# One layer kernel: five weight matrices stored in DRAM panel by panel instead of row by row

**Trace summary.** How to read it: one execution, slowest core, us unless ns; L and a number is a source line. 1 busy time by engine, 2 the same in 40 slices (tenths; PEclk the granted TensorE clock), 3 DMA queues, 4 the chain that set the end, 5 groups by cost and what they waited for, 6 DMA issues and landing times.

```text
span 3748.5 us, 30238 instructions
## 1 busy us (share of the span) xinstructions
PE 3282.9 (88%) x11390; PEld 2132.4 (57%) x11390; DVE 2441.7 (65%) x3688; ACT 368.1 (10%) x817; POOL 1341.7 (36%) x1003
## 2 busy tenths in 40 slices
PE   3798888899988789499999999999799998989980
PEld 3743333376654688356888888888444443434430
DVE  5537999935761349868998754444655655656669
ACT  0112222202221100201000000000000000000000
POOL 0004666601000013212228888887322323333333
PEclk9899989996559999799999999999899999999995
DMA  9632222248635778677999999999999999999995
GB/s 283 217 115 89 68 67 90 68 135 275 219 103 179 265 268 305 238 260 306 399 420 378 383 379 375 383 373 364 415 419 416 419 416 417 420 417 419 419 419 225
DMA packets 377937, 1108.41 MB, mean 296 GB/s; under 512 B 62865, under 2 KB 264129, under 8 KB 272449
## 3 DMA queue, kind: packets, MB, share of 16 engines
q0 software_dynamic: 119872, 574.80, 39.7%
q1 hardware_dynamic: 257920, 531.68, 39.1%
HBM read 1068.48 MB, written 37.93 MB: 295 GB/s over the span
## 4 chain that ended last, share of the span: by engine, by line
DMA 28%; POOL 13%; PE 12%; DVE 10%; issue 4%; ACT 0%; DVEq 0%; PEldq 0%; POOLq 0%
DMA resid<-in_expert_v,picks 13%; DMA region_b<-in_expert_v,picks 11%; POOL gmat L1415 9%; PE ps L1251 6%; PE ps L1278 5%; DMA region_b<-in_expert_u,picks 3%; POOL region_b L1408 3%; DVE region_b L1599 3%; DVE area L1616 2%; DMA wring<-in_w_qp 1%; POOL wring L1408 1%; DVE small L1476 1%; POOL resid L1408 1%; PE ps L1235 0%; DMA resid<-in_expert_u,picks 0%
## 5 line engine op out<-in xcount | busy, mean ns | idle before, releaser
L1300 PE MATMUL ps<-area,wring 128*128 128x256 f32 x4096 | 884.3, 380 | 0.6 <-ACT resid L1351 0.6
L1300 PEld LDWEIGHTS ps<-area,wring 128*128 128x128 f32 x4096 | 780.3, 191 | 104.4 <-ACT resid L1351 0.8
L1616 DVE SCALAR_TENSOR_TENSOR area<-region_b,small,area 128x2048 f32<-128x2048 f32 x167 | 392.4, 2351 | 263.3 <-DMA region_b<-in_expert_v,picks 259.6
L1599 DVE CUSTOM_DVE_ANT_0 region_b<-region_b,ps 128x2048 f32<-128x2048 f32 x171 | 386.8, 2286 | 230.5 <-DMA region_b<-in_expert_u,picks 229.5
L1408 POOL DMA_INDIRECT region_b<-in_expert_u,picks x211 | 239.6, 1136 | 830.5 <-DVE hidden L1599 444.8
L1312 PE MATMUL ps<-wring 128*128 128x512 f32 x1024 | 452.9, 605 | 58.7 <-DVE wring L1647 50.2
L1312 PE MATMUL ps<-wring,area 128*128 128x512 f32 x1024 | 446.1, 599 | 26.9 <-DVE area L1647 26.9
L1415 POOL DMA_INDIRECT gmat<-small,picks x256 | 403.5, 1576 | 78.1 <-issue 77.8
L1408 POOL DMA_INDIRECT region_b<-in_expert_v,picks x169 | 221.3, 1309 | 485.7 <-DVE area L1616 426.9
L1312 PEld LDWEIGHTS ps<-wring 128*128 128x128 f32 x1024 | 198.8, 195 | 312.4 <-issue 275.4
L1312 PEld LDWEIGHTS ps<-wring,area 128*128 128x128 f32 x1024 | 196.7, 193 | 276.1 <-issue 245.1
(11 more groups left out here) (278 smaller groups left out, 3428.5 us busy)
## 6 DMA issues: line engine op xcount, KB each, us to landing
wring<-in_expert_ut SPq DMA_DIRECT2D x128, 1024.0 KB, 8.6
wring<-in_expert_v SPq DMA_DIRECT2D x128, 1024.0 KB, 9.1
wring<-in_w_ada SPq DMA_DIRECT2D x48, 2048.0 KB, 9.4
wring<-in_w_in SPq DMA_DIRECT2D x16, 2048.0 KB, 9.2
wring<-in_w_out SPq DMA_DIRECT2D x16, 2048.0 KB, 9.2
wring<-in_w_qp SPq DMA_DIRECT2D x16, 2048.0 KB, 15.3
gmat<-zero POOLq DMA_DIRECT2D x16, 1024.0 KB, 16.2
resid<-in_x SPq DMA_DIRECT2D x8, 1024.0 KB, 12.3
```

The source lines that it names most:

```text
L1300: mm = pe.matmul(ps[:, 4 + a % 4, 0:DT], w[:, k, :], h2T_rest[:, k, P:3 * P], start=(k == 0), stop=(k == KD - 1))
L1599: dve.tensor_tensor_reduce(gather_buf[b], gather_buf[b], h2[t] if r < FROM_PSUM else h2_psum, 1.0, 0.0, ALU.mult, ALU.add, hiddens[t][:, s ...
L1616: ins = dve.scalar_tensor_tensor(a, gather_buf[b], coef[:, s:s + 1], a, ALU.mult, ALU.add)
```

**Timings so far.**

| | before |
|---|---|
| median of 3 executions | 3754.04 us (3753.52 to 3757.88) |
| profiled execution: its time, its span | 3750.67 us, 3748.5 us |
| busy: TensorE matmul, VectorE, GpSimd | 88%, 65%, 36% |
| mean granted clock of TensorE | 0.915 |
| 0 to 94 us: share of the DMA engines busy, rate | 0.93, 283 GB/s |
| 187 to 281 us | 0.36, 115 GB/s; TensorE matmul busy 93.09 us of 94 |
| last third of the span, most slices | 0.9 and more, 415 to 420 GB/s |
| 1312 to 1406 us | 0.78, 269 GB/s |
| DMA packets | 377937, of them 264129 under 2 KB |
| panel loads, issue to landing, median | `w_ada` 9.4 us, `w_in` and `w_out` 9.2, `w_qp` 15.3 |

**Task.**

```python
mod = silu(c) @ w_ada + b_ada                     # six vectors of 2048: sh1, sc1, gt1, sh2, sc2, gt2
h = layernorm(x) * (1 + sc1) + sh1
q, k, v, u = split(h @ w_in)                      # 1024 columns each
attn = dilated_window_attention(rope(q), rope(k), v)     # 16 heads of 64
y = gelu(s5_scan(u));  y = y * sigmoid(y @ w_glu + b_glu)
x = layernorm(ALPHA * x + (1 + gt1) * (concat(rmsnorm(attn), rmsnorm(y)) @ w_out), ln1_g, ln1_b)
h2 = layernorm(x) * (1 + sc2) + sh2
s = (h2 @ w_qp) . sub_keys                        # 8 heads, 2 x 128 product keys; the top 16 experts of 16384
x = layernorm(ALPHA * x + (1 + gt2) * (gates * gelu(h2 . expert_u[e])) @ expert_v[e], ln2_g, ln2_b)
```

**Change tried.** The host stores each of the five matrices as a stack of panels: for panel n and partition p one row of DRAM holds `w[k*128 + p, 256*n : 256*(n+1)]` for all k, one after the other. The tile in `wring` gets the same contents as before. Loads, their order, their sizes and all that computes are as they were.

```diff
         def panels_of(w, cols, rows=KD):
-            v = w.rearrange("(k p) n -> p k n", p=P)
-            return [(v[:, :, n:n + PC], rows) for n in cols]
-
-        ada = w_ada.rearrange("l a b -> (l a) b")
-        win = w_in.rearrange("l a b -> (l a) b")
-        ADA1 = panels_of(ada, range(0, 2 * D, PC))
-        UP = panels_of(win, range(3 * AW, 3 * AW + SW, PC))
...
+            v = w.rearrange("(n p) (k c) -> n p k c", p=P, c=PC)
+            return [(v[n // PC], rows) for n in cols]
+
+        ADA1 = panels_of(w_ada, range(0, 2 * D, PC))
+        UP = panels_of(w_in, range(3 * AW, 3 * AW + SW, PC))
+        ADA2 = panels_of(w_ada, range(2 * D, 6 * D, PC))
+        QKV = panels_of(w_in, range(0, 3 * AW, PC))
+        GLU = panels_of(w_glu, range(0, SW, PC), SC)
+        OUT = panels_of(w_out, range(0, D, PC))
+        QP = panels_of(w_qp, range(0, PH * 2 * P, PC))
...
+_PANELS = ('w_ada', 'w_in', 'w_glu', 'w_out', 'w_qp')
+
+def in_panels(w):
+    a = np.asarray(w)[0]
+    a = a.reshape(a.shape[0] // P, P, a.shape[1] // PC, PC).transpose(2, 1, 0, 3)
+    return np.ascontiguousarray(a).reshape(a.shape[0] * P, a.shape[2] * PC)
...
-        a = np.ascontiguousarray(inputs[name])
+        a = in_panels(inputs[name]) if name in _PANELS else np.ascontiguousarray(inputs[name])
```

**Forecast.** TensorE and VectorE were taken to set the pace from 187 to about 1190 us; 9 us (start) + 7 us (`w_qp`) took 3754 to 3738 us. The range, its limits not given here, allowed a 15 us start or nothing from `w_qp`.

**After the run.** New time over old: 0.992, so faster.

| | before | after |
|---|---|---|
| median, measured side by side | 3753.92 us (4 runs, 3753.52 to 3757.88) | 3726.00 us (4 runs, 3721.29 to 3726.41) |
| ratio, 95% interval | | 0.992 (0.9903 to 0.9938) |
| profiled execution: its time, its span | 3750.67 us, 3748.5 us | 3726.28 us, 3724.1 us |
| busy: TensorE matmul, VectorE, GpSimd | 88%, 65%, 36% | 88%, 66%, 36% |
| panel loads, issue to landing, median: `w_ada`, `w_in`, `w_out`, `w_qp` | 9.4, 9.2, 9.2, 15.3 us | 8.4, 7.8, 8.9, 8.8 us |

What follows compares the result with a forecast made beforehand.

Steps and rivals of the forecast that it cites:

- What the change acts on: Whole kernel: only weight-panel transfers shorten, gaining time only where a panel load ends a wait on the path, at two places.
- A 2 MB panel from about 6.9 to 5.0 us: Panel loads: 304 GB/s when full becomes 419 GB/s; a lone load lands about 2 us sooner than its 9.4 us.
- Start, 9 us: First sixteen panels: savings add up along the chain of panels 1, 2, 5, 6, 12 and 14, taken as 9 us.
- everything behind moves up whole: Behind the first sixteen panels: everything moves up by the start's saving, 9 us.
- Nothing between 187 and 1190 us: Between the two places: TensorE and VectorE set the pace, and a panel landing sooner waits in its slot; no gain.
- `w_qp`, 7 us: `w_qp` for the first tokens: larger packets hold their own against the gathers' 8 KB packets, easing TensorE's 8.3 us wait; 7 us.
- The sum: Whole kernel: 9 + 7 = 16 us, expected to last to the end, giving 3738 us.
- freed contention: No place named: some more gain beyond a start of up to 15 us, allowed for only in the range.
- The fear that slower gathers would eat the gain: 1310 to 1765 us: long panel packets delay gathers, 1 us at each of some 30 rows, about 3770 us; slower 0.07.

**Why the prediction was right, and where a step missed.**

**What the change acts on.** It was said that only transfers of panels get shorter and that only panel loads at the end of a wait on the path can give time. That held: with `w_in`, `w_glu` and `w_out` alone in 16 KB runs the ratio was 0.9993, within its uncertainty of 1. The main cause of the 28 us is the size of the DMA packets: with the same panels in one piece of DRAM but fetched in 1 KB runs, the kernel took 3751.75 us against 3756.16 before, at an unchanged 348 GB/s. Larger packets act in two ways. Alone, a queue of panels moves 434 GB/s instead of 348. Beside another queue the engines take packets of the two nearly one for one, and a panel in 16 KB packets gets 62.6% of their time against the gathers instead of 14.4%. The stages where another queue is busy gave 8.0 and 12.2 us, the start, where the panels are alone, 5.3 us.

**A 2 MB panel from about 6.9 to 5.0 us.** Right in the difference, which came out of rates of 304 and 419 GB/s; a full queue measured 348 and 434 GB/s, 6.0 and 4.8 us. The rate of a first stretch with gaps and very small packets in it had made the old load look slower than it was.

**Start, 9 us.** The mechanism was right and the sum along the chain close: the lead reached 8.0 us before the last two TensorE panels. But 5.3 us arrived at the first projection. The step that missed is that everything behind moves up whole: TensorE's clock fell from 1.00 to 0.50 earlier in its pass over the fourteenth panel (number 13), which took 11.47 us instead of 8.80. This part is not the change's alone, as it varies from run to run: with the zeros stored early and the start as in the kernel before, the pass took 11.32 us, and with panels in 4 KB runs 9.17 us, where the projection started 7.1 us earlier than before.

**Nothing between 187 and 1190 us.** It was said that TensorE and VectorE set the pace there. This step failed. It was taken from one stretch (187 to 281 us, 0.36 of the DMA engines busy) and carried over to attention, where the profile had 0.82 (843 to 937 us) and landings of up to 31.8 us, because 16 MB of zeros are stored there. VectorE waited 12.0 us for `w_ada`; with the change it does not, and the stage is 8.0 us shorter. That the zeros were to blame was shown on the kernel before: with their stores moved ahead, the stage took 235.7 instead of 244.0 us, still with 1 KB runs. (The kernel gained nothing by it, 3759.93 us against 3756.16, as the zeros then held up a `w_in` panel.)

**`w_qp`, 7 us.** It was said that larger packets hold their own against the gathers. That is the mechanism that the packet counts show, but its size was off: the stretch gave 12.2 us. The wait of 8.3 us vanished altogether, and with it 2.5 us that TensorE lost afterwards at a clock of 0.60, and a later wait of 1.2 us. With `w_qp` alone in 16 KB runs 9.9 us were gained there, and a 2.9 us wait for `w_out` took its place. One reading was wrong, too: the load of 28.92 us, asked for at 1310.26 us, is not the one that TensorE stood 8.3 us for. That one was asked for at 1293.90 us and took 25.2 us; the one of 28.92 us ended the wait of 1.2 us.

**The sum.** 16 us were forecast, 28 us came, inside the range; by the traces one term was too large by 3.7 us, one too small by 5.2 us, and one of 8.0 us was missing. That the time still lay inside the range was in part luck: its room for a faster kernel was meant above all for a start that gives up to 15 us, and the start gave 5.3; "freed contention" filled it, in a stage that the forecast had at nothing. `w_ada` alone brought 16.6 us and `w_qp` alone 9.0 us, 25.6 us together. The fear that slower gathers would eat the gain was right in its first half: their median landing went from 10.2 to 25.9 us in the 29 us where they meet the `w_qp` loads. No wait on the path ended with them there, so the second half did not come.

**What to carry to other kernels.**

Look for the panel loads by stage, with the queue beside them: the same 2 MB load took 9 us in most places and 29 to 32 us where another queue was busy, and that is where longer runs paid most. Compare the packet sizes of queues that work at the same time, in a stretch where neither is empty: in a longer one the shares mix with the time that one queue had alone. A matrix read by column panels costs nothing to store panel by panel if the host does it; 4 KB runs already brought 26 us (ratio 0.9938, against 0.992 with 16 KB, with intervals that overlap). Where a wait of TensorE of several microseconds goes, count also what it loses at the lower clock behind it; and moving the competing traffic elsewhere helps only if the place has slack in its loads, not merely idle DMA engines.

**What the runs showed of the hardware.**

- A full queue of loads from DRAM to 128 partitions moved 348 GB/s in packets of 1 KB (scattered or in one piece alike), 415 GB/s at 4 KB and 434 GB/s at 16 KB.
- Two queues that both have work share the engines by packet, nearly one for one: panels against gathers of 8 KB rows 588 to 593 packets at 1 KB, 593 to 589 at 4 KB and 370 to 427 at 16 KB, which is 14.4%, 36.7% and 62.6% of the engines' time; panels at 1 KB against zeros at 3.9 KB 1524 to 1472.
- 64 one-column matmuls with their weight loads take 13.79 us at a granted clock of 0.50 (164 to 178 us). The same 64 took 13.79 us also from 46 to 60 us, where the profile gives 1.00; which of the two the clock was there stays open. The pass that began at 1.00 right behind the transposes took 8.80 us.
